# Two PSUM banks in turn for the cross value sums, and a gate product issued one projection block later

## The chip, the cores and the metric

The program runs on the eight cores of one Trainium2 chip, one batch element per core; the cores don't exchange data. The time of a run is that of its slowest core in device microseconds (us). Engines are named as in the profile: PE (TensorE matmul), PEld (its weight loads), DVE (VectorE), ACT (ScalarE), POOL (GpSimd) and SP (SyncE, which issues DMAs).

## The reference, cut to what matters

The model has two layers. An mLSTM layer comes first and is not touched. The second is stick-breaking attention: 16 heads of width 128 over 2048 positions, with keys `K` and values `V` shared by the batch element's whole sequence, and a SiLU gate `Z` on the result, followed by the output projection and a layer norm:

```
u = x @ w_in;  q, z = split(u)
zz   = q k^T * 128**-0.5                         # per head, strictly causal
A    = sigmoid(zz) * prod_{s<j<t} (1 - sigmoid(zz_tj))
att  = A @ v
y    = (att * silu(z)) @ w_out;  x = LayerNorm(ALPHA * x + y)
```

`silu(z) = sigmoid(z) * z`. The kernel computes the sigmoid on ACT and the product with `z` on DVE; that product is what "gate's product" means below.

## The kernel before, in words

The first part (mLSTM, its output projection and norm) ends near 1300 us. The part around the change is the attention, from about 1300 to 2440 us, after which only the tail of the output projection is left.

**Units and steps.** A head is cut into query groups `gq` of 512 positions, and each group into units (`units`, one for each 512-wide key block `sb_` from the diagonal one down to 0). Group 0 has one unit, group 1 two, group 2 three, group 3 four: ten units a head, here called positions 0 to 9; positions 0, 1, 3 and 6 are diagonal units. A unit has four steps, i = 0 to 3, one for each 128 queries. The order of all work is written out by hand in the loop `for k in range(NUN + 2)` (L1056), step by step, and each engine executes its share in that order:

- `front(n + 1)` (L1047): the score matmul of the next step (L948) into one of banks 0 to 2, and its sigmoid on ACT (L951) into one of three buffers `U`.
- `scan` (L970): on DVE, the running product of the sigmoids.
- `sub` (L978): on DVE, the differences of the scan, which are the attention weights, in bf16.
- `trans` (L982): a DMA transpose, issued by SP, of that tile into `AT`, one of three buffers.
- `av` (L989): at the steps i = 1 and i = 3, two matmuls (L999) of the unit two units back. They add its weighted values to bank `obank` = 3. They need all four transposes of their unit. The first pair of a diagonal unit starts a new sum in the bank. When the group's last unit is through (`sb_ == 0`, second pair), DVE multiplies the sum by the gate (L1008), and SP writes the result to `mid_b`. The next group's first `av` comes two steps later and has to wait for L1008, since it is the same bank.
- `fill` (L1085): 1.6 matmul chunks on average of `proj_stream` (L869), the projections of the next half head.

**The projection stream.** A block is 16 matmuls (L882) into one bank, in four chunks of four. Kinds and key blocks come in the order K0 K1 Q0 Q1 V0 V1 Z0 Z1, then K2 K3 Q2 Q3 V2 V3 Z2 Z3. Banks 4, 5 and 6 are used in turn, so that a bank is used again three blocks later. After a block of kind K, Q or V, ACT copies the bank (L891, L894, L897); after a block Z, ACT takes the sigmoid into one of five buffers `SZ` (L903), and DVE, as the next thing in its order, multiplies by the bank itself (L905). Z2 is finished at position 4, i = 1; Z3 at position 4, i = 3; Z0 of the next head at position 9, i = 1; Z1 ahead of the scan at position 9, i = 3. After every block of key block 3, POOL loads the next weights (`ld_wr`, L859, 512 KB).

`PT` is the eighth bank, declared bf16, which held transposes in the mLSTM part (L634, L695) and is idle in the attention. The class `KB` keeps for each tile who wrote and read it last, and puts waits on semaphores in front of what needs them; accesses of one bank by two engines are kept apart as if all were writes.

Of the kernel before, what the change touches and what calls it, by code (L numbers as in the profile page):

```python
# [7 lines left out]
F32 = mybir.dt.float32  # L8
BF16 = mybir.dt.bfloat16
AF = mybir.ActivationFunctionType  # L10
ALU = mybir.AluOpType
# [7 lines left out]
NH_B = 16  # L19
# [4 lines left out]
class KB:  # L24
# [40 lines left out]

    def _deps(self, e, R, W):
        for k in R:
            self._wait(e, self.lastw.get(k))
        for k in W:
            for kk in (k, *self.over(k)):  # L70
                self._wait(e, self.lastw.get(kk))
                for d in self.reads.get(kk, ()):
                    self._wait(e, d)

    def _record(self, tag, R, W):
        for k in R:
            lst = self.reads.setdefault(k, [])
            lst[:] = [d for d in lst if d[0] != tag[0]]
            lst.append(tag)
        for k in W:  # L80
            self.lastw[k] = tag
            self.reads[k] = []

    @staticmethod
    def _norm(R, W):
        R2, W2 = [], []
        for k in R:
            if isinstance(k, tuple) and k[0] == "ps":
                W2.append(k[:2])
            elif k == "PT":  # L90
                W2.append(k)
            else:
                R2.append(k)
        for k in W:
            W2.append(k[:2] if (isinstance(k, tuple) and k[0] == "ps") else k)
        return R2, W2
# [54 lines left out]
def build():  # L151
# [21 lines left out]
    with contextlib.ExitStack() as es:  # L173
        kb = KB(nc, es)
        M = es.enter_context(nc.sbuf_tensor("M", [128, 207 * 512], BF16))
        PS = [es.enter_context(nc.psum_tensor(f"PS{i}", [128, 512], F32)) for i in range(7)]
        PT = es.enter_context(nc.psum_tensor("PT", [128, 1024], BF16))
        V, G, A_, P_ = nc.vector, nc.gpsimd, nc.scalar, nc.tensor

        def mv(lo, cols, dt=BF16, key=None, grp=None):  # L180
            nb = cols * (2 if dt == BF16 else 4)
            ap = M[:, lo // 2:(lo + nb) // 2]
            if dt != BF16:
                ap = ap.bitcast(dt)
            if key is not None:
                kb.reg(key, lo, nb, grp)
            return ap
# [241 lines left out]
        for i in range(4):  # L429
# [4 lines left out]
              R=["PRT"], W=["HG"])  # L434
# [108 lines left out]
        for h in range(2):  # L543
# [8 lines left out]
                                             in1=GB[:, 8:16].unsqueeze(1).broadcast_to([128, NT, 8]), op=ALU.add),  # L552
              R=[("ps", 5), "GB"], W=["SPF"])
        kb.op("dve", lambda: V.tensor_tensor(out=gi3, in0=g3[:, :, 0:8],
                                             in1=GB[:, 0:8].unsqueeze(1).broadcast_to([128, NT, 8]), op=ALU.add),
              R=[("ps", 5), "GB"], W=["GI"])
# [4 lines left out]
              R=["MASKC", "SPF"], W=[("ps", 4)])  # L561
# [3 lines left out]
              R=["ONE32", "SPF"], W=[("ps", 0)])  # L565
        qk_full(0, 1, 3)
        kb.op("pe", lambda: P_.transpose(out=PS[6][:, 0:128], in_=AA, identity=ID32),
              R=["AA", "ID32"], W=[("ps", 6)])
        kb.op("dve", lambda: V.tensor_reduce(out=SMX[:, 0:1], in_=PS[6][:, 0:128], axis=AX.X, op=ALU.max),
              R=[("ps", 6)], W=["SMX"])  # L570
        qk_full(1, 0, 3)
        kb.op("pe", lambda: P_.matmul(PS[0][0:1, 0:128], lhsT=SMX[:, 0:1], rhs=ID32, start=True, stop=True),
              R=["SMX", "ID32"], W=[("ps", 0)])
        kb.op("dve", lambda: V.tensor_copy(out=hv(SD1)[:, :, 1:17], in_=th(PS[0][0:1, 0:128])),
              R=[("ps", 0)], W=["SCN"])
# [3 lines left out]
              R=["SCN"], W=["SCN"])  # L579
        kb.op("dve", lambda: V.tensor_copy(out=th(ROW[:, 2, :]), in_=hv(SR2)[:, :, 1:17]), R=["SCN"], W=["ROW"])  # L580
        kb.op("dve", lambda: V.tensor_tensor(out=th(ROW[:, 3, :]), in0=hv(SR2)[:, :, 0:16], in1=hv(SD0)[:, :, 1:17],
                                             op=ALU.add), R=["SCN", "ROW"], W=["ROW"])
        kb.op("dve", lambda: V.tensor_tensor(out=ROW[:, 3, :], in0=ROW[:, 3, :], in1=ROW[:, 2, :], op=ALU.subtract),
              R=["ROW"], W=["ROW"])
# [240 lines left out]
        VVs = [mv(144 * K + 4 * K * i, S).rearrange("p (t n) -> p t n", t=NT) for i in range(2)]  # L825
# [10 lines left out]
        SZ = [mv(80 * K + 2 * K * i, 512, F32, ("SZ", i)) for i in range(NSZ)]  # L836
# [7 lines left out]
        AT = []  # L844
# [14 lines left out]
        def ld_wr(i):  # L859
            if i < 64:  # L860
                kb.dma("pool", f"wr{i % 4}", WR[i % 4], b_wp[i], W=[("WR", i % 4)])

        scale = 128.0 ** -0.5
        zbank = [0, 1, 2]
        obank = 3
        pbank = [[4, 5, 1, 2, 3, 6]]
        x1k = lambda tb: [("X1T", 4 * tb + j) for j in range(4)]

        def proj_stream():  # L869
            nbk = 0  # L870
            kinds = "KQVZ"
            for h in range(NH_B):
                order = [(k, 2 * half + tb) for half in range(2) for k in range(4) for tb in range(2)]
                par = h % 2
                for k, tb in order:
                    u = 4 * h + k
                    kind = kinds[k]
                    w = u % 4
                    bank = pbank[0][nbk % len(pbank[0])]
                    nbk += 1  # L880
                    for c in range(KC):
                        kb.op("pe", lambda: P_.matmul(PS[bank][:, :], lhsT=WR[w][:, c, :], rhs=XTv[:, tb, c, :],  # L882
                                                      start=(c == 0), stop=(c == KC - 1)),
                              R=[("WR", w)] + x1k(tb), W=[("ps", bank)], inc=(c == KC - 1))
                        if c % 4 == 3 and c != KC - 1:
                            yield None
                    if tb == 3:
                        ld_wr(u + 4)
                    bsl = slice(tb * 512, (tb + 1) * 512)
                    if kind == "K":  # L890
                        kb.op("act", lambda: A_.copy(out=KTs[par][:, bsl], in_=PS[bank][:, :]),  # L891
                              R=[("ps", bank)], W=[("KTs", par, tb)])
                    elif kind == "Q":
                        kb.op("act", lambda: A_.copy(out=QTs[par][:, bsl], in_=PS[bank][:, :]),  # L894
                              R=[("ps", bank)], W=[("QTs", par, tb)])
                    elif kind == "V":
                        kb.op("act", lambda: A_.copy(out=VT[:, bsl], in_=PS[bank][:, :]),  # L897
                              R=[("ps", bank)], W=[("VT", tb)])
                        kb.dmat(f"vt{tb}", VVs[par][:, 4 * tb:4 * tb + 4, :], VT[:, bsl], R=[("VT", tb)],
                                W=[("VV", par, tb)])  # L900
                    else:
                        zs = (h * 4 + tb) % NSZ
                        kb.op("act", lambda: A_.activation(out=SZ[zs], in_=PS[bank][:, :], func=AF.Sigmoid),  # L903
                              R=[("ps", bank)], W=[("SZ", zs)])
                        kb.op("dve", lambda: V.tensor_tensor(out=SZ[zs], in0=SZ[zs], in1=PS[bank][:, :], op=ALU.mult),  # L905
                              R=[("ps", bank), ("SZ", zs)], W=[("SZ", zs)])
                    yield None

        bstream = proj_stream()
# [2 lines left out]
        def bpull(to):  # L912
            while pulled[0] < min(to, 64 * NH_B):
                next(bstream, None)
                pulled[0] += 1
# [21 lines left out]
        def lanes(k):  # L937
            h, gq, sb_ = units[k]
            diag = sb_ == gq
            return h, gq, sb_, diag, [((i + 1) * 128 if diag else 512) for i in range(4)]  # L940
# [48 lines left out]
        def av(k, pr):  # L989
            h, gq, sb_, diag, ws = lanes(k)  # L990
            par = h % 2
            at = k % NAT
            if gq > 1:
                bpull(64 * h + (64 if sb_ == 0 and pr == 1 else 56))
            for jj in range(2):
                j = 2 * pr + jj
                f0 = j * 128 if diag else 0
                last = sb_ == 0 and j == 3
                kb.op("pe", lambda: P_.matmul(PS[obank][:, f0:512], lhsT=VVs[par][:, sb_ * 4 + j, :],  # L999
                                              rhs=AT[at][:, j, f0:512],  # L1000
                                              start=(diag and j == 0), stop=last, skip_group_check=True),
                      R=[("VV", par, sb_)] + [("AT", at, i) for i in range(j if diag else 0, 4)], W=[("ps", obank)], inc=(jj == 1))
            if sb_ == 0 and pr == 1:
                zs = (h * 4 + gq) % NSZ
                m = (h * 4 + gq) % 3
                direct = h == NH_B - 1
                dst, dk = (MX[gq], ("MX", gq)) if direct else (MS[m], ("MS", m))
                kb.op("dve", lambda: V.tensor_tensor(out=dst, in0=PS[obank][:, :], in1=SZ[zs], op=ALU.mult),  # L1008
                      R=[("ps", obank), ("SZ", zs)], W=[dk])
                if not direct:  # L1010
                    kb.dma("sp", f"ms{m}", mid_b[gq][:, h, :], MS[m], R=[("MS", m)], W=[("m2", h, gq)])
                if h == NH_B - 1:
                    group_done(gq)
# [17 lines left out]
        def group_done(g):  # L1031
            opleft[0] += 64
# [23 lines left out]
        for k in range(NUN + 2):  # L1056
            last = k >= NUN - 10
            h, pos = k // 10, k % 10
# [31 lines left out]
            for i in range(4):  # L1090
                n = 4 * k + i
# [21 lines left out]
def _get_nc():  # L1113
    if "nc" not in _NC_CACHE:
        _NC_CACHE["nc"] = build()
    return _NC_CACHE["nc"]
# [39 lines left out]
```

How the kernel before makes its waits and increments, by code:

```python
    def _wait(self, e, dep):  # L40
        if dep is None:
            return
        sn, v = dep
        if sn == "pe" and e == "pe":
            return
        if self.seen[e].get(sn, 0) >= v:
            return
        self.seen[e][sn] = v
        self.eng[e].wait_ge(self.semobj[sn], v)
# [48 lines left out]
    def op(self, e, fn, R=(), W=(), inc=True):  # L98
        R, W = self._norm(R, W)
        self._deps(e, R, W)
        ins = fn()
        if inc:
            self.cnt[e] += 1
            ins.then_inc(self.sem[e], 1)
            tag = (e, self.cnt[e])
            pr, pw = self.pend[e]
            self._record(tag, list(pr) + list(R), list(pw) + list(W))
            self.pend[e] = ([], [])
        else:
            self.pend[e][0].extend(R)
            self.pend[e][1].extend(W)
        return ins
# [1 line left out]
    def dma(self, q, slot, out, in_, R=(), W=(), A=(), **kw):  # L114
        for k in A:
            self._wait(q, self.lastw.get(k))
        if slot not in self.dsem:
            s = self.es.enter_context(self.nc.semaphore("d_" + slot))
            self.dsem[slot] = [s, 0]
            self.semobj["d_" + slot] = s
        self._deps(q, R, W)
        ent = self.dsem[slot]
        ent[1] += 16
        self.eng[q].dma_start(out=out, in_=in_, **kw).then_inc(ent[0], 16)
        self._record(("d_" + slot, ent[1]), R, W)
```

## Time and profile before

| | us |
|---|---|
| median of the runs before | 2689.38 |
| lowest of the runs before | 2685.87 |
| profiled execution, its own time | 2708.24 |
| profiled execution, span of its slowest core (core 6) | 2707.1 |
| spans of its eight cores | 2669.8 to 2707.1 |
| PE / DVE / ACT busy, share of that span | 95% / 71% / 39% |

The profile is of core 6 unless another is named. A matmul's end is modelled, so that its row is longer than the time until the next one can start; idle time is counted from that modelled end. In a timeline, the brackets at the end of a row give the idle time of the engine ahead of it and what ended it.

### The profile page before, as it was taken

To read this page: it belongs to the slowest core of one execution; us is meant where nothing else is said; L and a number is where in the kernel's file an instruction comes from. 1 tells how busy PE (TensorE), PEld (TensorE's weight loads), DVE (VectorE), ACT (ScalarE), POOL (GpSimd) and SP (SyncE) were. 2 spreads that over 40 slices of the span, in tenths; PEclk is the share of its full clock that TensorE was granted. 3 is DMA by queue.
4 is the path that set the end of the run, shared out by engine and by line. 5 is a ranking of instruction groups with operands and counts; after the bars stand their busy time and mean duration, and the time that the engine had idled before them with its cause. 6 is when DMAs were issued, how large, how long until landed. Compare 5 with 4: busy or idle time off the path is not lost.

```text
span 2707.1 us, 47149 instructions; the slowest of 8 cores (2669.8 to 2707.1 us)
## 1 busy us (share of the span) xinstructions
PE 2574.4 (95%) x13428; PEld 1294.1 (48%) x13691; DVE 1924.2 (71%) x3318; ACT 1044.2 (39%) x2259; POOL 186.5 (7%) x348
## 2 busy tenths in 40 slices
PE   6999999999999998999999999999999999989897
PEld 2555555555555663444444444444444444434343
DVE  3555555555555446667699999999999999977777
ACT  2444444444444552223434433434343434331111
POOL 1001000000001100000000000000000000001110
PEclk9999999999999999889999999999999999999999
DMA  9704135141303317666666776666768776676553
GB/s 150 136 10 70 29 54 86 32 81 26 56 10 67 64 35 204 189 187 174 119 109 105 112 114 110 113 109 112 114 117 115 113 108 110 107 150 186 163 180 120
DMA packets 435756, 287.42 MB, mean 106 GB/s; under 512 B 374960, under 2 KB 399152, under 8 KB 431664
## 3 DMA queue, kind: packets, MB, share of 16 engines
q1 hardware_dynamic: 409440, 163.75, 30.2%
q0 software_dynamic: 26064, 120.66, 24.8%
q8 instruction: 116, 1.90, 0.3%
q14 instruction: 136, 1.11, 0.2%
HBM read 238.74 MB, written 49.81 MB: 107 GB/s over the span
## 4 chain that ended last, share of the span: by engine, by line
PE 71%; DVE 10%; DMA 7%; issue 6%; ACT 3%; SPq 1%; POOL 0%; DVEq 0%; ACTq 0%; POOLq 0%
PE PS L882 27%; PE PS L328 13%; PE PS L595 10%; PE PS L478 7%; PE PS L612 5%; PE PS L999 4%; DMA M<-M 4%; PE PS L948 3%; DVE M L497 3%; DMA M<-xT 1%; SPq L135 1%; DMA y<-M 1%; DVE M L970 1%; ACT M L489 1%; DVE M L494 1%
## 5 line engine op out<-in xcount | busy, mean ns | idle before, releaser
L882 PE MATMUL PS<-M 128*128 128x512 bf16 x4011 | 973.3, 380 | 4.2
L970 DVE TENSOR_TENSOR_SCAN M<-M 128x513 f32<-128x513 f32 (+3 forms) x640 | 695.3, 1095 | 70.8 <-ACT M L951 59.1
L882 PEld LDWEIGHTS PS<-M 128*128 128x128 bf16 x4096 | 398.6, 98 | 461.5 <-issue 4.3
L951 ACT ACTIVATE M<-PS 128x512 f32<-128x512 f32 (+3 forms) x640 | 340.4, 534 | 470.8 <-PE PS L948 297.0
L328 PE MATMUL PS<-M 128*128 128x512 bf16 x2006 | 477.2, 398 | 29.0 <-DVE M L355 12.9
L595 PE MATMUL PS<-M 128*128 128x512 bf16 x1969 | 472.4, 379 | 4.7 <-ACT M L615 0.6
L978 DVE TENSOR_TENSOR M<-M 128x512 bf16<-128x512 f32 (+3 forms) x640 | 364.6, 590 | 0.2
L328 PEld LDWEIGHTS PS<-M 128*128 128x128 bf16 x2048 | 206.5, 101 | 293.5 <-issue 132.1
L595 PEld LDWEIGHTS PS<-M 128*128 128x128 bf16 x2048 | 195.0, 98 | 197.0 <-issue 0.5
L478 PE MATMUL PS<-M 128*128 128x512 bf16 x989 | 242.4, 388 | 24.3 <-DMA M<-xT 18.9
L605 DVE SCALAR_TENSOR_TENSOR M<-M 128x256 f32<-128x256 f32 x128 | 54.4, 425 | 276.0 <-ACT M L603 276.0
L612 PE MATMUL PS<-M 128*128 128x256 bf16 x2048 | 244.5, 273 | 0.0
L612 PEld LDWEIGHTS PS<-M 128*128 128x128 bf16 x2048 | 200.4, 98 | 50.5
L948 PE MATMUL PS<-M 128*128 128x512 bf16 (+3 forms) x631 | 219.0, 347 | 0.8
L999 PE MATMUL PS<-M 128*128 128x512 bf16 (+3 forms) x627 | 167.7, 347 | 41.8 <-DMA M<-M 19.2
L271 POOL TENSOR_TENSOR M<-M 128x1 f32<-128x1 f32 x160 | 88.0, 550 | 1158.1 <-DVE M L679 840.7
L497 DVE SCALAR_TENSOR_TENSOR M<-M 128x512 f32<-128x512 f32 x192 | 144.2, 751 | 21.5 <-DVE M L497 1.4
L375 ACT ACTIVATE M<-M 128x1024 f32<-128x1024 f32 x64 | 75.9, 1234 | 212.5 <-DVE M L371 212.5
L478 PEld LDWEIGHTS PS<-M 128*128 128x128 bf16 x1024 | 96.3, 99 | 127.0 <-issue 35.4
L355 DVE SCALAR_TENSOR_TENSOR M<-M,PS 128x512 f32<-128x512 f32 x128 | 87.4, 683 | 77.7 <-PE PS L328 64.6
L658 ACT ACTIVATE M<-M 128x257 bf16<-128x257 f32 x120 | 61.5, 513 | 161.8 <-DVE M L655 147.1
L999 PEld LDWEIGHTS PS<-M 128*128 128x128 bf16 x640 | 55.6, 97 | 119.2 <-issue 69.7
(116 smaller groups left out, 1809.0 us busy)
## 6 DMA issues: line engine op xcount, KB each, us to landing
M<-b_wp POOLq DMA_DIRECT2D x64, 512.0 KB, 5.8
y<-M SPq DMA_DIRECT2D x42, 512.0 KB, 2.8
M<-a_g POOLq DMA_DIRECT2D x8, 2048.0 KB, 17.1
M<-x SPq DMA_DIRECT2D x32, 512.0 KB, 5.2
M<-y POOLq DMA_DIRECT2D x28, 512.0 KB, 5.0
M<-M SPq DMA_TRANSPOSE x720, 2.8
y<-M POOLq DMA_DIRECT2D x22, 512.0 KB, 3.2
M<-a_qk POOLq DMA_DIRECT2D x16, 512.0 KB, 9.3
```

What stands on the lines that cost most here:

```text
L271: kb.op("pool", lambda: G.tensor_tensor(out=y, in0=v, in1=NH, op=ALU.pow), R=rk + ["NH"], W=[wk])
L328: kb.op("pe", lambda: P_.matmul(PS[bank][:, :], lhsT=self.lhs(t, c), rhs=self.wo(nb, c), start=(c == 0), stop=(c == KC - 1)), R=midk + sel ...
L478: kb.op("pe", lambda: P_.matmul(PS[bank][:, :], lhsT=WQK[s][:, c, :], rhs=XTv[:, tb, c, :], start=(c == 0), stop=(c == KC - 1)), R=[("WQK" ...
L497: kb.op("dve", lambda: V.scalar_tensor_tensor(out=ACC[u], in0=UB[u][:, k:k + 512], scalar=wk(k), in1=ACC[u], op0=ALU.mult, op1=ALU.add), R ...
L595: kb.op("pe", lambda: P_.matmul(PS[1][:, :], lhsT=XTv[:, t // 4, c, (t % 4) * 128:(t % 4 + 1) * 128], rhs=WAG[h % 2][:, c, :], start=(c == ...
L612: kb.op("pe", lambda: P_.matmul(PS[2][:, 0:256], lhsT=XTv[:, t // 4, c, (t % 4) * 128:(t % 4 + 1) * 128], rhs=WAV[h % 2][:, c, :], start=( ...
L882: kb.op("pe", lambda: P_.matmul(PS[bank][:, :], lhsT=WR[w][:, c, :], rhs=XTv[:, tb, c, :], start=(c == 0), stop=(c == KC - 1)), R=[("WR", ...
L948: kb.op("pe", lambda: P_.matmul(PS[zb][:, 0:w], lhsT=QTs[par][:, t0:t0 + 128], rhs=KTs[par][:, sb_ * 512:sb_ * 512 + w], start=True, stop= ...
L951: kb.op("act", lambda: A_.activation(out=U[us][:, 512 - w:512], in_=PS[zb][:, 0:w], func=AF.Sigmoid, scale=-scale), R=[("ps", zb)], W=[("U ...
L970: kb.op("dve", lambda: V.tensor_tensor_scan(out=rev(P[ps], 512 - w, 513), data0=rev(U[us], 512 - w, 513), data1=d1, initial=init, op0=ALU. ...
L978: kb.op("dve", lambda: V.tensor_tensor(out=A[as_][:, 0:w], in0=P[ps][:, 513 - w:513], in1=P[ps][:, 512 - w:512], op=ALU.subtract), R=[("Pb ...
L999: kb.op("pe", lambda: P_.matmul(PS[obank][:, f0:512], lhsT=VVs[par][:, sb_ * 4 + j, :], rhs=AT[at][:, j, f0:512], start=(diag and j == 0), ...
```

## The change

Value sums go to bank 3 and to the bank of `PT`, read as fp32, in turn from group to group. The gate's product of a block Z isn't issued with the block: it is put on the list `zpend`, and issued when the next block has been issued, or ahead of the next L1008 if that comes first; at the end of the last head's stream both are issued.

```diff
-        obank = 3
+        OB = [(PS[3][:, :], ("ps", 3)), (PT[:, :].bitcast(F32), "PT")]
...
+        zpend = []
+
+        def zflush(n):
+            while zpend and n:
+                n -= 1
+                zs, bank = zpend.pop(0)
+                kb.op("dve", lambda: V.tensor_tensor(out=SZ[zs], in0=SZ[zs], in1=PS[bank][:, :], op=ALU.mult),
+                      R=[("ps", bank), ("SZ", zs)], W=[("SZ", zs)])
...
                         kb.op("act", lambda: A_.activation(out=SZ[zs], in_=PS[bank][:, :], func=AF.Sigmoid),
                               R=[("ps", bank)], W=[("SZ", zs)])
-                        kb.op("dve", lambda: V.tensor_tensor(out=SZ[zs], in0=SZ[zs], in1=PS[bank][:, :], op=ALU.mult),
-                              R=[("ps", bank), ("SZ", zs)], W=[("SZ", zs)])
+                        zpend.append((zs, bank))
+                    if len(zpend) > 1 or kind != "Z":
+                        zflush(1)
+                    if h == NH_B - 1 and kind == "Z" and tb == 3:
+                        zflush(2)
                     yield None
...
+            ob, ok = OB[(4 * h + gq) % 2]
...
-                kb.op("pe", lambda: P_.matmul(PS[obank][:, f0:512], lhsT=VVs[par][:, sb_ * 4 + j, :],
+                kb.op("pe", lambda: P_.matmul(ob[:, f0:512], lhsT=VVs[par][:, sb_ * 4 + j, :],
...
             if sb_ == 0 and pr == 1:
...
+                zflush(2)
                 dst, dk = (MX[gq], ("MX", gq)) if direct else (MS[m], ("MS", m))
-                kb.op("dve", lambda: V.tensor_tensor(out=dst, in0=PS[obank][:, :], in1=SZ[zs], op=ALU.mult),
-                      R=[("ps", obank), ("SZ", zs)], W=[dk])
+                kb.op("dve", lambda: V.tensor_tensor(out=dst, in0=ob, in1=SZ[zs], op=ALU.mult),
+                      R=[ok, ("SZ", zs)], W=[dk])
```

## Rows read from the trace of the kernel before

**Rows 1.** Spans and mean granted clock, two cores of one die.

```profile
core 5: 2687.8 us, clock 0.991
core 6: 2707.1 us, clock 0.982
```

**Rows 2.** Stretches: PE, PEld, DVE, ACT, POOL busy us (instructions), granted clock, DMA share, GB/s.

```profile
1100.00:1200.00 100.00, 99.29 (x375) 41.44 (x381) 64.51 (x89) 26.78 (x24) 3.29 (x6) 0.81 0.67 187
1500.00:1600.00 100.00, 98.19 (x464) 45.35 (x472) 92.74 (x124) 40.72 (x79) 3.69 (x7) 1.00 0.69 109
```

**Rows 3.** PE timeline in one head, around three waits at L999.

```profile
1606.53 0.54 PE L999 MATMUL PS<-M 128*128 128x512 bf16 x2 [0.79 <-DMA M<-M]
1606.91 1.89 PE L882 MATMUL PS<-M 128*128 128x512 bf16 x8
...
1612.63 0.33 PE L948 MATMUL PS<-M 128*128 128x384 bf16 x1
1613.37 0.54 PE L999 MATMUL PS<-M 128*128 128x512 bf16 x2 [0.40 <-DVE M L1008]
...
1627.50 0.38 PE L948 MATMUL PS<-M 128*128 128x512 bf16 x1
1628.66 0.54 PE L999 MATMUL PS<-M 128*128 128x512 bf16 x2 [0.78 <-DVE M L1008]
```

**Rows 4.** DVE timeline, same head and later: sums' products L1008, gate products L905.

```profile
1603.45 0.68 DVE L1008 TENSOR_TENSOR M<-PS,M 128x512 bf16<-128x512 f32 x1
...
1612.54 0.68 DVE L1008 TENSOR_TENSOR M<-PS,M 128x512 bf16<-128x512 f32 x1
...
1623.07 0.69 DVE L905 TENSOR_TENSOR M<-M,PS 128x512 f32<-128x512 f32 x1 [0.86 <-ACT M L903]
...
1627.83 0.68 DVE L1008 TENSOR_TENSOR M<-PS,M 128x512 bf16<-128x512 f32 x1
...
1664.10 0.69 DVE L905 TENSOR_TENSOR M<-M,PS 128x512 f32<-128x512 f32 x1 [1.20 <-ACT M L903]
...
1749.08 0.68 DVE L1008 TENSOR_TENSOR M<-PS,M 128x512 bf16<-128x512 f32 x1
```

**Rows 5.** Waits over the whole span: us in total, times, longest us.

```profile
PE PS L999 <- DMA M<-M: 19.2, 14, 6.5
PE PS L999 <- DVE M L1008: 17.3, 29, 0.9
```

**Rows 6.** Waits from 1387 to 2404 us (heads 1 to 14): total, times, longest.

```profile
DVE M L970 <- ACT M L951: 47.1, 60, 2.6
DVE M L905 <- ACT M L903: 24.0, 29, 1.2
PE PS L999 <- DVE M L1008: 16.0, 27, 0.8
PE PS L999 <- DMA M<-M: 8.3, 11, 2.4
```

**Rows 7.** SP timeline: the write of a group's result behind eleven transposes.

```profile
1606.79 0.52 SPq L124 DMA_DIRECT2D mid_b<-M  x1
```

**Rows 8.** DMA issues: count, KB each, median us from issue to landing.

```profile
M<-b_wp POOLq DMA_DIRECT2D x64, 512.0 KB, 5.8
...
M<-M SPq DMA_TRANSPOSE x720, 2.8
```

**Rows 9.** Timeline: where Z3's product will stand, and block Q0's first weight load.

```profile
1633.98 1.28 DVE L970 TENSOR_TENSOR_SCAN M<-M 128x513 f32<-128x513 f32 x1
...
1636.01 0.74 PEld L882 LDWEIGHTS PS<-M 128*128 128x128 bf16 x4
```

**Rows 10.** Timeline: last subtractions of position 0, the load beside them, its first `av`.

```profile
1670.51 1.14 DVE L978 TENSOR_TENSOR M<-M 128x384 bf16<-128x384 f32 x2
...
1672.75 0.53 POOL L124 DMA_DIRECT2D M<-b_wp  x1 [22.50 <-PE PS L948]
...
1679.35 0.54 PE L999 MATMUL PS<-M 128*128 128x512 bf16 x2
```

More of the change, by code:

```diff
@@ L998, in av @@
                 last = sb_ == 0 and j == 3
-                kb.op("pe", lambda: P_.matmul(PS[obank][:, f0:512], lhsT=VVs[par][:, sb_ * 4 + j, :],
+                kb.op("pe", lambda: P_.matmul(ob[:, f0:512], lhsT=VVs[par][:, sb_ * 4 + j, :],
                                               rhs=AT[at][:, j, f0:512],
                                               start=(diag and j == 0), stop=last, skip_group_check=True),
-                      R=[("VV", par, sb_)] + [("AT", at, i) for i in range(j if diag else 0, 4)], W=[("ps", obank)], inc=(jj == 1))
+                      R=[("VV", par, sb_)] + [("AT", at, i) for i in range(j if diag else 0, 4)], W=[ok], inc=(jj == 1))
             if sb_ == 0 and pr == 1:
```

## The prediction, made before the change was run

> **What bounds the kernel now.** I read the cores first. Core 6, which was profiled, ends last; its mean clock is 0.982 against 0.991 on core 5, which ends at 2687.8 [rows 1]. The stretches say where that went: from 1100 to 1200 us, in the mLSTM's output projection, the granted clock was 0.81 (1.95 GHz, between the two levels of 1.2 and 2.4 GHz) with PE 99% busy, and in the attention 1.00, the 2.4 GHz level [rows 2]. So the profiled execution, 2708.2 us, stands 18.9 above the median of 2689.4 for a reason outside the change's stage; what I work out is a difference, and I take it off the median.
>
> In the attention PE and DVE are both over 90% busy [rows 2], so busy shares don't decide. I set what PE must do against what a head takes. Eight matmuls of 512 columns take 1.89 us and one row is 0.38 long [rows 3], so one starts every (1.89 - 0.38) / 7 = 0.216 us. By the code a head has 256 of them in projections, and 40 scores and 40 value matmuls, 28 of each full and four each of 128, 256 and 384 columns, which is worth 34 full ones: 256 + 68 = 324, times 0.216 = 70.0 us. Two heads took 1749.08 - 1603.45 = 145.6, that is 72.8 each [rows 4]. PE sets the pace, and about 2.8 us a head are stalls.
>
> The PE timeline shows the stalls, all ahead of value matmuls. In the head from 1603 on, two end with L1008 [rows 3]: the second starts 1628.66 - 1627.50 = 1.16 us after the matmul ahead of it instead of 0.216, which loses 0.94; the first loses 0.74 - 0.17 = 0.57 (a matmul of 384 columns stands ahead of it). The bracket shows 0.16 to 0.17 less each time, since the matmul's modelled end lies later than the next possible start. They come after the one-unit group and after the two-unit group: DVE executes L1008 at 1612.54 and 1627.83 [rows 4], by when PE is two steps on and wants bank 3. Over the span there are 29 such waits with 17.3 us of bracket time [rows 5], 27 of them, with 16.0, in heads 1 to 14 [rows 6]. The third stall of the head, at 1606.53, ends with a transpose's landing [rows 3].
>
> **The change part by part.**
>
> *Two banks.* The first value matmul of a group no longer waits for the L1008 of the group before; the one that it now depends on is a whole group older, at the nearest 1613.37 - 1603.45 = 9.9 us back [rows 3, 4]. Removed: 17.3 + 29 x 0.165 = 22.1 us, all on PE's path. What would be late next at those places is the transposes. The write of the last group's result is issued on SP right behind the fourth transpose of position 1, and that was at 1606.79 [rows 7]; with the median landing of 2.8 us [rows 8] the tiles were there by 1609.6, 3.8 us before PE's matmul at 1613.37. Nothing else stands behind the bank there, so I take the full 22.1 (ends: 0 if the time is given back elsewhere, 22.1). The matmuls and L1008 themselves stay, 0.68 us each; the other bank adds no instruction, and no work of the attention uses it.
>
> *The gate's product later.* The same 64 products of 0.69 us. What goes is DVE's wait for the sigmoid that has only just been issued: 0.86 at Z2 and 1.20 at Z1 in the head shown [rows 4], 24.0 us in heads 1 to 14 [rows 6]. DVE isn't the bound, so this is worth only what reaches PE through the transposes. Three moves follow. Z2's product goes from position 4, i = 1, to right ahead of that position's L1008, behind that position's last `sub`s; Z3's goes behind block K0 of the next head; Z0's goes to where Z1's was, and Z1's goes behind block K2. All are still ahead of the last `sub` of position 0, so there only the wait is saved and not the 0.6 us that a product adds to DVE's order. No DMA is moved against another on SP or POOL: the write behind L1008 keeps its place, and the weight loads depend on PE alone.
>
> What this is worth lies at position 0. Its `sub`s ended at 1671.65 (1670.51 + 1.14) and its first value matmul started at 1679.35, 7.7 us later; beside them POOL's 512 KB load went out at 1672.75 [rows 10], and such a load takes 5.8 us against 2.8 for a transpose [rows 8]. If DVE gets there up to 1.2 us earlier against PE, a transpose more is out ahead of the load. All landing waits of heads 1 to 14 are 8.3 + 11 x 0.165 = 10.1 us [rows 6]; ends 0 and 10.1. They also include waits at other positions that this doesn't touch, so I take 4, nearer the lower end.
>
> *Do the two gains stay together?* DVE also waits 47.1 us in 60 waits for the scores' sigmoids [rows 6], 3.4 us a head; these follow PE. Where PE is 1.5 us earlier DVE is let go 1.5 us earlier, so I don't expect the gain to be lost to a DVE that stays behind.
>
> *The bank held longer.* Each Z block's bank is now free one block later. The tightest is Z3: its product will stand just ahead of the scan at 1633.98, and its bank is wanted by block Q0, whose weight load started at 1636.01 [rows 9]. On the old clock of events the product would end at 1634.67; PE comes 0.94 earlier (1635.07) since the wait at 1628.66 is gone, and DVE 0.86 + 0.6 earlier (1633.2), since Z2's wait has gone and Z3's product no longer stands ahead. That leaves 1.9 us. The nearest rows bound the cost of a wait there: 0 with this slack, and 0.69 for a full product if the slack were gone, 15 times, 10 us. I take 0. The Trainium skill, page "PSUM — Partial Sum Buffer", section "Summary: rules for kernel authors", says to evacuate promptly because the memory is tight, which speaks against this edit; by that rule the sum would lose those 10 us, and no run here yet shows which holds.
>
> *Sum.* -22.1 - 4 + 0 = -26.1. The profiled execution would be 2682.1; from the median, 2689.4 - 26.1 = 2663. The tail behind the last head waits for nothing that the change moves (17.3 - 16.0 = 1.3 us of L1008's waits lie outside heads 1 to 14, in the first head) and keeps its length.
>
> **The rivals.**
>
> *PE meets the transposes.* PE comes 1.5 us earlier to position 0, where it already waits for a landing, and if DVE's tiles are no earlier against the load, half of that is given back there: 14 x 0.75 = 10.5, and the 4 us don't come. Gain 22.1 - 10.5 = 11.6, time 2678. For it: the wait is there already [rows 3], and so is the load beside the transposes [rows 10], in every head by the code. Against it: DVE's waits of 0.86 and 1.20 lie ahead of just these tiles.
>
> *Projection waits for its bank* (slower). Place: block Q0 of the next half, bank of Z3. It decides once DVE is more than 1.9 us later against PE than worked out above; each us beyond costs PE as much, 15 times. With 2.7 us beyond, 15 x 2.7 = 41 us are lost against 26 gained: 2704. For it: DVE has no idle time in that stretch to catch up. Against: its order there gets shorter by a product and a wait.
>
> *A lower clock* (slower). If a denser PE is granted 0.81 in the attention too, 100 us of it do 375 matmuls instead of 464 [rows 2], which costs 19.2 us; two such stretches make 2663 + 38 = 2701. Against: at 98% busy the attention was granted 1.00 throughout, and the change adds 2 to 3 points. The Trainium skill, page "TensorE: Matmul & The Clock Gate", section "Seeing it yourself", knows a current limit that takes a whole die to 13/16 once three of its cores run dense matmuls; the 0.81 agrees, the whole die doesn't, as core 5's mean is 0.991.
>
> *The change doesn't do what it says*: the waits named L1008 are something else's, and nothing moves, 2689. The transposes that were there long before [rows 7] speak against it.
>
> **How the numbers follow.** Forecast 0.64, 2663, its own range 2650 to 2674 (22.1 + 10.1 + a few us of DVE's time at the lower end; 16 gained at the upper). PE meets the transposes 0.22, 2678. Bank 0.06, 2704. Clock 0.05, 2701. Nothing 0.03, 2689. The range of 2650 to 2684 takes in the first two and leaves the last three out. Two per cent, 54 us, is about what a measurement of this kernel can tell from no change. Faster by that would need more than all stalls of the stage, 14 x 2.8 = 39 us: 0.03. Slower needs the bank or the clock at twice the price given: 0.03. Within 2%: 0.94.
>
> **What would show it.** Right: no wait of L999 for L1008 in heads 1 to 14, DVE's waits at the gate product under 3 us, heads of 70.7 to 71.2 us, no PE wait of L882 for the gate product. Half right: landing waits at L999 of 15 us and more in heads 1 to 14, nearly all at position 0. Wrong: projection matmuls that wait for the gate product, a granted clock under 1.00 between 1300 and 2400, or heads still over 72 us with the waits for L1008 gone.

## The result, and the profile after

The median is 2669.61 us, lowest 2661.02, against 2688.82 for the kernel before beside it: a ratio of 0.9927, 95% interval 0.991 to 0.9945, or 19.2 us. Both medians take in slow executions (two of six before; one of six after, in which one die's cores had a lower clock); the ratio and its interval are of the others, whose medians are 17.6 us apart. The forecast was 26.1 less, and within 2%. The profiled execution took 2669.47 us. Cores of the changed kernel:

```profile
core 5: 2668.3 us, clock 0.989
core 6: 2644.7 us, clock 0.994
```

Core 5 ends last now; the mean of the eight spans is 2656.2. The two stretches, in the columns of [rows 2]:

```profile
1100.00:1200.00 100.00, 97.06 (x450) 43.51 (x448) 74.54 (x105) 31.30 (x28) 3.83 (x7) 1.00 0.85 220
1500.00:1600.00 100.00, 99.40 (x480) 46.12 (x478) 94.85 (x125) 41.23 (x80) 4.22 (x8) 1.00 0.88 124
```

The attention issues 480 matmuls in 100 us where it issued 464, still at the 2.4 GHz level. The waits from 1300 to 2400 us, which answer to [rows 5, 6] (value matmuls are L1012 now, under `PS` or `PT` by their bank; the group's product is L1022, the gate's L875):

```profile
DVE M L982 <- ACT M L963: 65.0, 62, 9.5
...
PE PT L1012 <- DMA M<-M: 12.5, 2, 8.7
PE PS L1012 <- DMA M<-M: 9.9, 7, 3.4
...
DVE M L875 <- ACT M L912: 1.5, 1, 1.5
```

No L1012 waits for L1022 any more, and the 24.0 us of DVE's waits at the gate product are one wait of 1.5. What is left on PE is landings. The two in `PT` (3.8 and 8.7 us) stand in the last head, behind head 14, where the kernel before has such waits too (up to 10.9). The timeline of head 4, all engines, shows how both edits work and what is late next:

```profile
1575.09 0.53 POOL L124 DMA_DIRECT2D M<-b_wp  x1 [8.65 <-PE PS L960]
...
1578.28 0.68 DVE L1022 TENSOR_TENSOR M<-PS,M 128x512 bf16<-128x512 f32 x1
...
1578.54 0.54 PE L1012 MATMUL PT<-M 128*128 128x512 bf16 x2
...
1591.46 0.68 DVE L875 TENSOR_TENSOR M<-M,PS 128x512 f32<-128x512 f32 x1
...
1592.06 0.68 DVE L1022 TENSOR_TENSOR M<-PT,M 128x512 bf16<-128x512 f32 x1
...
1592.31 0.53 POOL L124 DMA_DIRECT2D M<-b_wp  x1 [8.49 <-PE PS L960]
...
1597.61 0.68 DVE L875 TENSOR_TENSOR M<-M,PS 128x512 f32<-128x512 f32 x1
...
1601.33 0.59 PE L1012 MATMUL PS<-M 128*128 128x512 bf16 x2 [1.13 <-DMA M<-M]
...
1601.54 0.74 PEld L891 LDWEIGHTS PS<-M 128*128 128x128 bf16 x4
```

At 1578.54 PE starts the next sum in `PT`, 0.26 us after DVE began to read the old one from `PS`; in [rows 3] it had to wait for the end of that read. Z2's and Z3's products (1591.46 and 1597.61) have no bracket, where [rows 4] had 0.86. The last row but one is what is left: at position 4, where the kernel before lost little, PE waits 1.13 us for a landing. Nine microseconds before, POOL sent out a 512 KB load. The DMA issues of core 5 just ahead of that load and with it (count, KB each, median us to landing) say what it does to transposes:

```profile
M<-M SPq DMA_TRANSPOSE x4, 2.5
...
M<-b_wp POOLq DMA_DIRECT2D x1, 512.0 KB, 6.4
M<-M SPq DMA_TRANSPOSE x2, 7.2
```

The first row is the stretch from 1588 to 1592.2 us, the others from 1592.2 to 1594. Over heads 1 to 14 of all eight traces of this kernel, the 2605 transposes that start with no load under way and none in the next microsecond land in 2.42 us (median); the 452 that start in the first microsecond after a load land in 5.93, half a microsecond after the load itself.

For what follows I use two measures over the eight cores' traces, heads 1 to 14, means per core. One is the time of these heads, from L1022 of head 0's last group to that of head 14. The other is PE's wait by position: the idle time ahead of the weight load of a unit's first value matmul, less the 0.12 us that it always has. Before to after: heads 1014.0 to 992.8 (-21.2; 14 heads, median head 72.23 to 70.85); position 1 9.7 to 0 and position 3 15.8 to 1.0 (the waits for the group products); position 0 11.2 to 1.0; position 4 2.4 to 11.2. So position 4 takes back most of what position 0 gains (8.8 of 10.2). This second measure is larger than the time lost: for the waits for the group products it gives 9.7 + 15.8 = 25.5 before, where the brackets with 0.165 us each, as in the prediction, give 21.3. It says where PE waits; what an edit is worth I read from the heads.

### The profile page after: what moved, and what is told of

It is laid out like the page before. It is cut to its first block, busy times and chain, and to the rows that moved or that the text cites. A ratio compares the mean times of both kernels' runs of the same rounds, so it can differ in the third digit from the quotient of the medians.

```text
span 2668.3 us, 47411 instructions; the slowest of 8 cores (2644.7 to 2668.3 us)
## 1 busy us (share of the span) xinstructions
PE 2559.9 (96%) x13691; PEld 1291.8 (48%) x13691; DVE 1921.5 (72%) x3318; ACT 1047.0 (39%) x2259; POOL 186.3 (7%) x348
## 3 DMA queue, kind: packets, MB, share of 16 engines
q14 instruction: 136, 1.11, 0.2%
## 4 chain that ended last, share of the span: by engine, by line
PE 69%; DVE 11%; DMA 7%; issue 6%; ACT 3%; SPq 2%; POOL 0%; DVEq 0%; ACTq 0%; POOLq 0%
PE PS L891 29%; PE PS L595 10%; PE PS L328 8%; PE PS L478 7%; PE PS L612 5%; PE PS L960 4%; DVE M L497 3%; PE PT L1012 2%; DMA M<-M 2%; SPq L135 2%; DVE M L387 2%; PE PS L1012 2%; DMA y<-M 1%; DMA M<-xT 1%; ACT M L489 1%
## 5 line engine op out<-in xcount | busy, mean ns | idle before, releaser
L891 PE MATMUL PS<-M 128*128 128x512 bf16 x4096 | 984.7, 380 | 0.0
L891 PEld LDWEIGHTS PS<-M 128*128 128x128 bf16 x4096 | 399.3, 98 | 463.1 <-issue 7.0
L328 PEld LDWEIGHTS PS<-M 128*128 128x128 bf16 x2048 | 200.1, 99 | 286.3 <-issue 56.4
L595 PEld LDWEIGHTS PS<-M 128*128 128x128 bf16 x2048 | 194.9, 98 | 197.0 <-issue 0.5
L612 PEld LDWEIGHTS PS<-M 128*128 128x128 bf16 x2048 | 200.4, 98 | 50.5
L960 PE MATMUL PS<-M 128*128 128x512 bf16 (+3 forms) x640 | 222.7, 348 | 0.0
L478 PEld LDWEIGHTS PS<-M 128*128 128x128 bf16 x1024 | 96.0, 99 | 125.1 <-issue 32.3
L1012 PE MATMUL PT<-M 128*128 128x512 bf16 (+3 forms) x384 | 104.8, 355 | 12.5 <-DMA M<-M 12.5
L636 ACT ACTIVATE M<-PT,M 128x128 bf16<-128x128 bf16 x128 | 47.3, 369 | 164.3 <-PE PT L634 164.3
## 6 DMA issues: line engine op xcount, KB each, us to landing
M<-a_g POOLq DMA_DIRECT2D x8, 2048.0 KB, 17.6
```

The source lines that it names most:

```text
L328: kb.op("pe", lambda: P_.matmul(PS[bank][:, :], lhsT=self.lhs(t, c), rhs=self.wo(nb, c), start=(c == 0), stop=(c == KC - 1)), R=midk + sel ...
L478: kb.op("pe", lambda: P_.matmul(PS[bank][:, :], lhsT=WQK[s][:, c, :], rhs=XTv[:, tb, c, :], start=(c == 0), stop=(c == KC - 1)), R=[("WQK" ...
L595: kb.op("pe", lambda: P_.matmul(PS[1][:, :], lhsT=XTv[:, t // 4, c, (t % 4) * 128:(t % 4 + 1) * 128], rhs=WAG[h % 2][:, c, :], start=(c == ...
L612: kb.op("pe", lambda: P_.matmul(PS[2][:, 0:256], lhsT=XTv[:, t // 4, c, (t % 4) * 128:(t % 4 + 1) * 128], rhs=WAV[h % 2][:, c, :], start=( ...
L960: kb.op("pe", lambda: P_.matmul(PS[zb][:, 0:w], lhsT=QTs[par][:, t0:t0 + 128], rhs=KTs[par][:, sb_ * 512:sb_ * 512 + w], start=True, stop= ...
L1012: kb.op("pe", lambda: P_.matmul(ob[:, f0:512], lhsT=VVs[par][:, sb_ * 4 + j, :], rhs=AT[at][:, j, f0:512], start=(diag and j == 0), stop=l ...
```

## The experiments

All kernels here have one edit in common, so that they can be compared with each other: each DMA transpose is replaced by two plain copies of 64 partitions to the same place, so tiles are moved and not transposed. The parts of the change weren't tried with the transposes themselves; the first pair of runs shows how near the stand-in comes.

```diff
-        ent[1] += 16
-        self.eng["sp"].dma_start_transpose(out=out, in_=in_).then_inc(ent[0], 16)
+        src = in_.rearrange("p (j q) -> p j q", q=128)
+        for half in range(2):
+            ps = slice(64 * half, 64 * half + 64)
+            ent[1] += 16
+            self.eng["sp"].dma_start(out=out[ps, :, :], in_=src[ps, :, :]).then_inc(ent[0], 16)
```

| kernel | heads 1-14 | wait pos. 0 | pos. 4 | time over before's |
|---|---|---|---|---|
| before itself | 1014.0 | 11.2 | 2.4 | |
| after itself | 992.8 | 1.0 | 11.2 | 0.9927 (0.991 to 0.9945) |
| c_before | 1011.7 | 12.0 | 1.1 | 0.998 (0.9945 to 1.0015) |
| c_after | 990.5 | 4.0 | 8.8 | 0.9921 (0.9879 to 0.9963) |
| c_banks | 998.8 | 11.7 | 10.2 | 0.9931 (0.9905 to 0.9957) |
| c_gate | 1000.5 | 4.6 | 10.0 | 0.9931 (0.9891 to 0.9971) |
| c_late01 | 990.7 | 3.9 | 8.4 | one execution |
| c_zload | 991.6 | 3.6 | 10.7 | 0.983 (0.977 to 0.9891) |
| c_write | 1017.6 | 2.5 | 25.8 | one execution |
| c_zload_write | 1017.2 | 2.4 | 24.5 | 0.9968 (0.9943 to 0.9993) |
| c_zwait | 982.6 | 3.7 | 0 | 0.9873 (0.985 to 0.9897) |
| c_kzwait | 986.2 | 0 | 0.3 | 0.9874 (0.9846 to 0.9901) |
| c_before_kz | 1007.7 | 0 | 0 | 0.9969 (0.9936 to 1.0002) |

**The stand-ins: both kernels with copies.**

> The kernel before, with each DMA transpose replaced by two plain copies of 64 partitions each to the same place, so that tiles are moved but not transposed; the base of the runs below. Expected of every theory: PE still sets the pace, and the same two waits of the value matmuls for L1008 a head are there, 0.57 and 0.94 us of lost PE time, 17 to 23 us in heads 1 to 14; DVE still waits 0.9 to 1.2 us at Z2 and Z1. If the copies land earlier than transposes (2.2 to 2.8 us), the landing waits at position 0 shrink from 11 us, and heads 1 to 14 take 1000 to 1016 us.

> The changed kernel with the same copies in place of transposes. Expected if the mechanism carries over: no wait for the group's product, heads 1 to 14 at 983 to 996 us, 15 to 25 us less than the same with the old order; landing waits at position 0 under 2 us, at position 4 between 0 (SP quicker with copies) and 12 us.

Waits from 1300 to 2400 us on the slowest core of c_before (its value matmul is L1002, its group product L1011, its gate product L908):

```profile
DVE M L908 <- ACT M L906: 22.7, 30, 1.0
...
PE PS L1002 <- DVE M L1011: 17.7, 30, 0.9
PE PS L1002 <- DMA M<-M: 14.8, 14, 5.5
```

and of c_after (value matmul L1015):

```profile
PE PS L1015 <- DMA M<-M: 9.7, 14, 2.5
...
PE PT L1015 <- DMA M<-M: 6.8, 3, 5.4
```

The same waits go and the same ones stay as in [rows 5, 6] and after the change, and the heads gain the same: 1011.7 - 990.5 = 21.2. Position 0 keeps 4.0 us where the transposes left 1.0 and I had expected under 2. The stand-in serves for the heads. The tail behind head 14 is 299.7 us in the one and 299.6 in the other (means).

**One part alone.** c_banks issues the gate product at once; c_gate keeps one bank.

```diff
 c_banks
                         zpend.append((zs, bank))
-                    if len(zpend) > 1 or kind != "Z":
                         zflush(1)
-                    if h == NH_B - 1 and kind == "Z" and tb == 3:
-                        zflush(2)
 c_gate
-        OB = [(PS[3][:, :], ("ps", 3)), (PT[:, :].bitcast(F32), "PT")]
+        OB = [(PS[3][:, :], ("ps", 3))]
...
-            ob, ok = OB[(4 * h + gq) % 2]
+            ob, ok = OB[0]
```

> Two banks in turn, but the gate's product at once, as before (copies in place of transposes). Theory (each part pays for the other): the waits for the group's product are gone, but DVE still waits at Z1, so that PE, 1.5 us earlier, meets position 0's tiles: landing waits at position 0 larger than in the base by 4 us or more, heads 1 to 14 longer than in the changed kernel by 8 us or more. Rival (the banks carry it all, since DVE isn't the bound): within 3 us of the changed kernel over heads 1 to 14.

> The gate's product later, but one bank for the sums, as before (copies in place of transposes). Theory (each part pays for the other): waits for the group's product stay at 17 to 25 us of lost PE time in heads 1 to 14; landing waits at position 0 go to about 1 us; heads 1 to 14 shorter than the base by 4 to 10 us. Rival (the gate's product is worth nothing): within 2 us of the base.

Waits of c_banks (value matmul L1012), then of c_gate (L1015, group product L1025):

```profile
DVE M L878 <- ACT M L915: 23.1, 31, 2.1
...
PE PS L1012 <- DMA M<-M: 20.8, 23, 2.3
...
PE PT L1012 <- DMA M<-M: 6.4, 3, 5.1
```

```profile
PE PS L1015 <- DMA M<-M: 18.2, 16, 4.9
...
PE PS L1015 <- DVE M L1025: 5.9, 15, 0.4
```

The banks alone give 1011.7 - 998.8 = 12.9, the gate alone 11.2, both 21.2: each about half, and together 2.9 less than the sum. In c_banks every wait for the group product is gone, but position 4 goes from 1.1 to 10.2: PE gets there earlier and meets a landing. The load behind block Z3 starts just ahead of position 3's first value matmul (0.37 us in c_banks, median), so that the stall at that matmul, 0.94 us a head, stood between the load and position 4. PE is ready for position 4 (start of the weight load less its wait) 8.50 us after the load's start in c_before and 7.56 in c_banks; the last copy lands 8.06 and 8.25 after it (medians). I had expected that at position 0, which stays at 11.7. In c_gate the waits for the group product fall from 21.3 to 8.2, which I hadn't expected at all: position 3 falls from 15.8 to 3.1. By the order of the code DVE's wait for Z2's sigmoid lay ahead of that product. With it gone the product starts 2.02 us after the end of the group's last value matmul, where it took 2.97 (medians). So the two edits take some of the same stalls, and both feed position 4.

**Which products need to be late.** c_late01 has both banks, and issues Z2's and Z3's products at once; only Z0's and Z1's are late.

```diff
                         zpend.append((zs, bank))
+                        if tb > 1:
+                            zflush(2)
                     if len(zpend) > 1 or kind != "Z":
                         zflush(1)
-                    if h == NH_B - 1 and kind == "Z" and tb == 3:
-                        zflush(2)
```

> The changed kernel (copies in place of transposes), with only Z0's and Z1's products late; Z2's and Z3's are issued with their blocks, as before. Theory (at position 4 SP and the load set the landing, so what DVE gains at Z2 is lost there): heads 1 to 14 within 3 us of 990.5, position 4's wait within 2 us of 8.8, position 0's within 2 us of 4.0, DVE's waits at the gate product about 12 us. Rival (Z2's wait carries as much as Z1's): heads 1 to 14 at 994 us or more.

```profile
DVE M L878 <- ACT M L915: 15.2, 16, 2.7
...
PE PT L1015 <- DMA M<-M: 6.9, 3, 5.1
PE PS L1015 <- DMA M<-M: 6.7, 12, 1.1
```

DVE waits again, once a head, and the heads take 990.7 as in c_after (990.5). Against c_banks the late Z0 and Z1 are worth 998.8 - 990.7 = 8.1 us, nearly all at position 0 (11.7 to 3.9). With two banks, the late Z2 and Z3 are worth nothing: at position 4 PE doesn't wait for DVE's tiles but for something that DVE doesn't move. DVE's last subtraction there ends 0.79 us after the load's start in c_late01 and 0.77 ahead of it in c_after, and the last copy lands 8.0 and 8.1 us after that start (medians).

**What position 4 waits for.** Two theories: the load that goes out beside the last transposes (A), or SP, which gets to them only 3.25 us (median) after the last subtraction because a dozen DMAs are queued on it (B). c_zload wrote Z's load behind the next block; c_write moved the write of the group's result from SP to POOL; c_zload_write did both.

```diff
 c_zload
-                    if tb == 3:
+                    while wrpend:
+                        ld_wr(wrpend.pop(0))
+                    if tb == 3 and kind == "Z":
+                        wrpend.append(u + 4)
+                    elif tb == 3:
                         ld_wr(u + 4)
 c_write
-                    kb.dma("sp", f"ms{m}", mid_b[gq][:, h, :], MS[m], R=[("MS", m)], W=[("m2", h, gq)])
+                    kb.dma("pool", f"ms{m}", mid_b[gq][:, h, :], MS[m], R=[("MS", m)], W=[("m2", h, gq)])
```

> The changed kernel (copies in place of transposes), with POOL's weight load after block Z3 issued one block later, about 4.4 us. It tells what makes the landing wait at position 4, 8.8 us a core in heads 1 to 14. Theory A (the 512 KB load beside that position's last copies): these land 2.7 us after issue in place of 5.5, the wait at position 4 goes to 1 us or less, heads 1 to 14 from 990.5 to 980 to 984 us. Theory B (SP, which starts the last copy 3.3 us after its subtraction, because one DMA follows the other): landing is not what counts, the wait stays above 6 us, heads 1 to 14 at 988 to 992 us. Third outcome: the later load holds up position 5's or 6's copies, which have 2.4 and 3.7 us to spare, and the waits move there.

> The changed kernel (copies in place of transposes), with the write of a group's result issued by POOL instead of SP; one such write (0.5 us, 0.65 with its wait) stands on SP between the second and the fourth position. Theory B (SP's one-after-another): SP starts position 4's last copy about 0.7 us earlier (2.5 us after its subtraction), the wait at position 4 goes from 8.8 to 3 us or less. Theory A (the load beside it): SP's start moves the same way, but the copies still land beside the load; the wait falls by 3 us at most.

> Both of the edits above on the changed kernel (copies in place of transposes): the load after Z3 one block later, and the group's write on POOL. Theory A: what is left after the later load is position 0's 4 us; the write on POOL adds 1 to 3 us; heads 1 to 14 at 978 to 983 us, close to 14 times 70.0. Theory B: the same heads, but more of it from the write. Ratio to the kernel before 0.982 to 0.99.

c_zload told nothing of its question. The timeline of its core 0 at position 4 in head 6 (subtraction, then POOL's load), then that of c_after at the same place:

```profile
1735.88 1.27 DVE L998 TENSOR_TENSOR M<-M 128x512 bf16<-128x512 f32 x2
1737.91 0.53 POOL L124 DMA_DIRECT2D M<-b_wp  x1 [8.49 <-PE PS L968]
```

```profile
1740.08 1.27 DVE L993 TENSOR_TENSOR M<-M 128x512 bf16<-128x512 f32 x2
1742.12 0.53 POOL L124 DMA_DIRECT2D M<-b_wp  x1 [8.49 <-PE PS L963]
```

In both the load starts 0.8 us after the last subtraction (1737.91 - 1735.88 - 1.27 = 0.76, and 0.77). POOL executes little here and waits only until the weight tile is free, so a later place in the program is no later start. c_zload is therefore the same program as c_after in effect: heads 991.6 and 990.5, but ratios of 0.983 and 0.9921. That is how far the whole time of the slowest core can differ between two such comparisons, and why I judge by the heads.

c_write lost 27 us in the heads (990.5 to 1017.6). The timeline of its core 0 at the same place, and its waits for landings from 1300 to 2400 us on core 3, the slowest:

```profile
1749.80 0.55 POOL L124 DMA_DIRECT2D mid_b<-M  x1 [9.48 <-DVE M L1025]
1750.35 0.53 POOL L124 DMA_DIRECT2D M<-b_wp  x1
```

```profile
PE PS L1015 <- DMA M<-M: 26.2, 17, 2.6
...
PE PT L1015 <- DMA M<-M: 13.4, 7, 5.7
```

The load is now queued on POOL behind a write that waits for DVE. It starts 2.31 us after the last subtraction (median) instead of 0.77, and position 4's wait goes from 8.8 to 25.8, though SP starts the last copies 0.7 us earlier (2.54 after the subtraction against 3.25). Under B that should have helped; they land later, 7.37 us after their start against 5.46. But the load moved too, so B isn't settled by this run. Another 11.5 us stand at position 7 (0.1 in c_after), where a load of `b_wo` is queued behind a write in the same way: in head 5 of core 0 the copy that SP starts 0.15 us ahead of that load takes 8.45 us. c_zload_write is c_write again (1017.2), for the same reason.

**The loads held in earnest.** c_zwait makes Z's load wait for TensorE's product of the third block after, so that it falls behind position 6; c_kzwait also holds K's load by one block; c_before_kz holds the same two loads in the kernel before.

```diff
+        HOLD = {"Z": 3}
...
-        def ld_wr(i):
+        def ld_wr(i, after=()):
             if i < 64:
-                kb.dma("pool", f"wr{i % 4}", WR[i % 4], b_wp[i], W=[("WR", i % 4)])
+                kb.dma("pool", f"wr{i % 4}", WR[i % 4], b_wp[i], W=[("WR", i % 4)], A=list(after))
...
-                    if tb == 3:
+                    for e in wrpend:
+                        e[1] -= 1
+                    while wrpend and wrpend[0][1] <= 0:
+                        ld_wr(wrpend.pop(0)[0], [("ps", bank)])
+                    if tb == 3 and HOLD.get(kind):
+                        wrpend.append([u + 4, HOLD[kind]])
+                    elif tb == 3:
                         ld_wr(u + 4)
```

> The changed kernel with plain copies in place of the transposes (tiles moved, not transposed), and the load of Z's weights held by three projection blocks with a wait that is really on its engine: it waits for TensorE's product of that later block. In the run where the load was only written later in the program it started 0.8 us after position 4's last subtraction as before, since POOL waits for the weight tile alone, so that run told nothing of it. In the traces so far a copy that SP starts 0.3 us before the load lands in 2.1 us and one that it starts 0.3 us after it lands in 5.6 to 6.0 us, with the load. Theory A (the load beside): without it the last copies of position 4 land in 2 to 3 us, some 3 us earlier, TensorE's wait there falls from 8.8 us in heads 1 to 14 to under 1.5, heads 1 to 14 take 982 to 984 us (990.5 before), position 0 stays at about 4 us. Theory B (SP gets to them too late, 3.25 us after the last subtraction): they still land over 7 us after it, the wait stays at 7 to 9 us and the heads at 990 us. Wrong for both if the wait moves to position 5 or 6, where the load now lies.

> As the run before it, and K's load held by one projection block as well, so that it starts after the last copies of position 0 and not between the third's and the fourth's. Theory A: position 0's wait goes too (4.0 us in heads 1 to 14 to under 1), no landing wait above 2 us is left, heads 1 to 14 take 978 to 981 us, near the 70.0 us a head that TensorE's work alone takes; the whole time falls by 8 to 12 us against the changed kernel with copies. Theory B: position 0 stays at 4 us, as SP starts its last copies at the same time. Against both: the wait moves to position 1, which K's load now overlaps, or K's weights come late and the projection waits for them.

> The kernel before with plain copies in place of the transposes, and the two loads held as in the run before it. It tells whether the loads beside are also what the landing waits of the kernel before were (9.5 us in heads 1 to 14, most of it at position 0, 12.0 by weight loads), so that the late gate product was not needed for them. Theory A: position 0's landing wait goes, 8 to 10 us less; the waits for the group products (21.3 us) stay or grow by 1 to 3 us as TensorE comes earlier to them; heads 1 to 14 take 1001 to 1005 us (1011.7 before). Theory B, that the late product on DVE and so a late start of SP made it: position 0 stays at 10 to 12 us and the heads at 1010 us.

The timeline of c_zwait, core 0, head 6: the load that followed the subtraction of position 4 by 0.8 us now starts two positions on:

```profile
1733.49 1.27 DVE L1002 TENSOR_TENSOR M<-M 128x512 bf16<-128x512 f32 x2
...
1748.76 0.53 POOL L124 DMA_DIRECT2D M<-b_wp  x1 [21.72 <-PE PS L972]
```

The DMA issues say what that does. First c_after, core 0: the copy that SP starts from 1741.3 to 1742.05 us, and what starts from 1742.05 to 1743.5 with the load; then c_zwait at position 4, 1731.5 to 1740:

```profile
M<-M SPq DMA_DIRECT2D x1, 64.0 KB, 2.1
...
M<-b_wp POOLq DMA_DIRECT2D x1, 512.0 KB, 5.7
M<-M SPq DMA_DIRECT2D x2, 64.0 KB, 5.6
```

```profile
M<-M SPq DMA_DIRECT2D x10, 64.0 KB, 2.1
```

Position 4's wait is gone (8.8 to 0), the last copies land 3.41 us after their start instead of 5.46 (medians), although SP still starts them 2.97 us after the last subtraction. The heads take 982.6, as theory A said, 7.9 less than c_after and 982.6 / 14 = 70.2 a head; the median head is 69.97, PE's own work. This is the fastest form of the heads that I ran; with the transposes in place it wasn't tried, and over the whole time its interval meets that of c_after. Nothing moved to position 5 or 6. B falls: SP's queue takes its time, but by itself it costs nothing.

c_kzwait takes position 0's wait away too, and is worse than c_zwait by 3.6 us: K's load now goes out some 4 us ahead of Q's, less than the 5.8 us that one takes, and the two together hold up position 1, where 4.9 us are lost. Theory A's number (978 to 981) is missed by that; the price of a load beside a landing holds.

In the kernel before (with copies) the same holds take 1011.7 - 1007.7 = 4.0 us; I had expected 1001 to 1005. Position 0's 12.0 goes, position 1 grows from 9.7 to 14.6, and the waits for the group product stay:

```profile
PE PS L1011 <- DMA M<-M: 19.0, 8, 5.3
PE PS L1011 <- DVE M L1020: 15.6, 25, 0.9
```

So the landing waits of the kernel before at position 0 were such meetings as well; held back, K's load meets position 1 instead. In the kernels with the transposes the late gate product helps at position 0 by bringing tiles out earlier against the load, which starts 1.86 us after the last subtraction where it was 1.11: the last transposes land 4.13 us after SP's start, where they took 5.89 (medians).

## Why the prediction was right or wrong

*The size and the sign.* Right: -19.2 of the -26.1, in the range. The four signs that the prediction named for "right" came: no wait for L1022, 1.5 us of DVE's waits at the gate product, heads of 992.8 / 14 = 70.9 us, no PE wait of L891 for the gate product. But two terms were off in opposite ways, and that the sum lies this near is in part luck: in the stand-ins' heads 1 to 14 the banks alone are worth 12.9 where I had 20.5 (16.0 + 27 x 0.165), and the gate's product on top of them 998.8 - 990.5 = 8.3 where I had 4. The sum was 24.5 by the prediction, and 21.2 in the runs.

*Two banks, -22.1.* The term measured what it said: 21.3 us lost to L1008 in heads 1 to 14 before, none after. But only 12.9 of it stays when the banks are changed alone. The step that failed is "nothing else stands behind the bank there, so I take the full 22.1": I looked for the next late thing at the matmul itself, one unit back, and found 3.8 us of slack. The earlier PE met it at a later place with a landing, position 4, one unit behind the second of the two stalls: 9.1 us there (1.1 to 10.2).

*The gate's product, -4.* Undersized. Position 0's wait fell by 10.2 (11.2 to 1.0); by the starts of the matmuls, on the six cores with a row for each, from 8.0 to 0.6, and not by the 4 that I took. That part of the landing waits stood at other positions was right: of core 6's 10.2 us 5.5 were at position 0, 3.3 at position 7 and 1.3 at position 4. But position 0 also held short waits, and some that the profile puts down to the scan L970 (1.7 us a core), which I left out. It is Z0's and Z1's products that do it, 8.1 us in the stand-ins; Z2's and Z3's, which I costed together with them, do nothing beside two banks.

*Do the two gains stay together?* I asked only whether DVE follows PE. It does: its waits for the scores' sigmoids went from 47.1 us [rows 6] to 65.0, over a somewhat longer stretch, and position 4's last subtraction ends 0.8 us after the load's start in c_before and in c_banks. What doesn't follow is the landing, 8.1 to 8.3 us after that start in c_before, c_banks and c_after alike, while PE is ready for it 0.94 us earlier: +8.8 us at position 4 in the change itself.

*The bank held longer, 0.* Right. There is no wait of L891 for L875; in head 4 Z3's product ends at 1598.29 and Q0's first weight load starts at 1601.54, 3.2 us later, of which 1.1 are PE's wait at position 4. Over heads 1 to 13 of the eight cores the median is 2.8 us, and 1.8 less that wait, where I had worked out 1.9. The rule of the Trainium skill, "PSUM — Partial Sum Buffer", "Summary: rules for kernel authors", to evacuate promptly, would have cost 10 us by my sum; with banks in turn over three blocks and that slack, holding a bank one block longer cost nothing here.

*The tail.* Its mean is 306.0 us before and 307.9 after. The slowest core has 317.9, where PE waits 10.0 us for a load of `b_wo`:

```profile
PE PS L328 <- DMA M<-b_wo: 10.0, 1, 10.0
```

Such waits of 3.5 to 10.0 us stand on four cores after the change, and one of 3.8 on one core before. The cores' spans fell by more than the metric: a mean of 2656.2 against 2681.1 for cores 0 to 5 of before, 24.9 less, where the slowest core's median fell by 19.2. Of the 24.9, 21.1 are the heads; 5.5 stand ahead of head 1, where the stand-ins differ by 0.5. Why the tails spread wasn't tried. The stand-ins' means don't show it, but the same waits for `b_wo` stand there, 3.6 to 4.4 us on four cores of c_after and 1.4 on one of c_before. An earlier PE may meet these loads more often; that stays open.

*The rivals.* "PE meets the transposes" came true by half: with the banks alone about what it said is given back, 9.1 us (1.1 to 10.2) against my 10.5, but at position 4, where I saw no load, and not at position 0. The bank rival and the lower clock didn't come: 1.00 in the stretch from 1500 with PE at 99.4%, and nowhere 0.81 from 1400 to 2340 us. The prediction's sign of a granted clock under 1.00 was too sharp: on five cores (two before) it stood once at the 1.2 GHz level for 3.4 us, each time at a landing wait of PE of 2.0 to 3.5 us (and in the last head at its longer waits, as before), which costs 1.7 us at most, as an estimate (half of 3.4). And the waits were what they were named.

## What to carry to other kernels

When a stall goes, look not only at the next thing behind the same instruction but at every later place where the freed engine meets a transfer; above all at transfers that start ahead of the stall and are waited for behind it, since the stall was part of their time. A load that is needed a long time later should not go out just when small transfers with a deadline do: give it a wait of its own, and check in the trace that its start moved, since a later line in the program alone is none. Before moving a transfer to another queue, see what waits in that queue behind it.

## What the runs showed of the hardware

- A transfer on SP's queue that starts just behind a big load on POOL's lands with the load and not in its own time. In c_after, heads 1 to 14 of eight cores: 64 KB copies and smaller ones with no load near land in 2.06 us; of those that start in the last microsecond ahead of a load the median is 2.12; of the 689 in the first microsecond after it 5.39, which is 0.19 after the load's own landing. Transposes are hit from both sides: 2.42 alone, 4.36 in the last microsecond ahead of a load, 5.93 behind it. In c_zwait, without the load, the copies of position 4 land in 2.1 again.
- The Trainium skill, "DMA: Bandwidth & Descriptors", "Queues, rings and completion order", says that each DMA engine takes turns between the queues that have work, a packet at a time. That the two queues share the engines agrees with these rows. By equal turns a copy of 2.06 us would take some 4 us, as an estimate; it measured 5.39; why it is longer, no run here shows.
